# TensorE's loop over pairs of experts written out, in a hybrid mixer and mixture-of-experts block

## The chip, the cores and the metric

One core of one Trainium2 chip runs the whole kernel in one launch. The metric is device time in microseconds. Three timed runs of the kernel before gave 2426.46, 2414.66 and 2426.45 us, median 2426.45 us.

## The reference, cut to what matters

One layer on 512 tokens of width 2048: a token mixer, then a mixture of 32 experts of which each token uses two, then a final norm. The part that the change touches is the second one.

```python
def expert_block(args):
    xblk, e = args
    h = jax.nn.silu(xblk @ w_gate[e]) * (xblk @ w_up[e])   # 2048 -> 512, twice
    return h @ w_down[e]                                    # 512 -> 2048
yb = lax.map(expert_block, (xb, block_e))
y = jax.ops.segment_sum(yb.reshape(p, d) * buf_w[:, None], buf_tok, num_segments=n)
```

All numbers are float32. Every expert's weights (12 MB an expert, 384 MB in all) are read once.

## The kernel before, in words

Five engines run programs of their own and meet at semaphores. The first part (to some 1200 us) is the token mixer; its matmuls stand at L557 to L587, and TensorE runs it in loops of the device: L591 (2 passes), L614 (4 passes) and L623 (2 passes). A pass of L614 is 576 matmuls.

The second part handles the 32 experts in 16 pairs, here called units 0 to 15. The 128 columns of TensorE's array are cut into four strips of 32, so that two experts' small groups of tokens are multiplied side by side (`pair_product`, L682). Each unit does, on TensorE:

- `gate_up(u, p, l)` for l from 0 to 7 (L721): two 1 MB chunks of weights each, 32 matmul records of the trace;
- after l = 0, `turn_selection(u)` (L708): 12 small products;
- after l = 2, 3, 4 and 5, one quarter of `gather(u + 1)` (L691): 48 bf16 matmuls each, which collect the tokens of the next unit;
- `turn_hidden(u)` (L736): it waits for VectorE's product `hh`, transposes it, and waits again for the copy `ht`;
- `back(u)` (L765): four times `down` (L743, 32 matmul records each and two 1 MB chunks) and four times `combine` (L757, 8 matmuls, which wait for the additions into `h` on VectorE).

So a unit uses 24 chunks of 1 MB. They come through `ring`, eight slots of 1 MB, which the SyncE queue fills: a chunk is issued once the product that last used its slot is through (L289, semaphore `used`), and TensorE waits for it in `landed` (L718, semaphore `ring_in`).

The order on TensorE is written out by hand. Unit 0 is plain code (L794 to L807). Units 1 to 14 stand in a loop of the device, `pe.Fori` (L808), with 7 passes of two units each, since the gathered tokens alternate between two buffers `xg[0]` and `xg[1]`. Unit 15 is plain code again (L811), without a gather. In the loop the unit's number is a register value: the waits compare with values that depend on it, and the flag `s` is loaded from `shared_b` at a computed place (L776). ScalarE has a loop of two units a pass as well (L513), VectorE (L1192) and SyncE (L296) have loops of one unit a pass.

Of the kernel before, what the change touches and what calls it, by code (L numbers as in the profile page):

```python
# [26 lines left out]
def hybrid_block(nc, x, norm1_g, mixer_w, b_gate, conv_w, ln_v_g, ln_v_b, sgu_w, sgu_b,  # L27
                 norm2_g, router_w, router_b, expert_w, final_g, consts, out):
    _, N, D = x.shape
    W = ln_v_g.shape[1]  # L30
    G = sgu_w.shape[1]
# [9 lines left out]
    PAIRS = E // 2  # L41
# [25 lines left out]
    with ExitStack() as ctx:  # L67
        def sb(name, shape, dt=F32):
            return ctx.enter_context(nc.sbuf_tensor(name, shape, dt))
# [25 lines left out]
        shared_b, shared_r = sb("shared_b", [1, PAIRS], I32), sb("shared_r", [P, PAIRS])  # L95
# [442 lines left out]
        def _(pe):  # L538
# [52 lines left out]
            with pe.Fori(0, WB) as i:  # L591
                q = i * 3 * KC + Q_CONV
# [21 lines left out]
            with pe.Fori(0, DB) as i:  # L614
                for r in range(2):
                    q = i * 2 * (KC + WC) + (Q_MERGE + r * (KC + WC))
# [74 lines left out]
            def gather(u, first, last_kc):  # L691

                for kc in range(first, last_kc):
                    pe.wait_ge(sel_ready, u + 1)
                    pe.wait_ge(xg_done, u * (KT // 4) + (kc + 1))
                    for j in range(4):
                        k = 4 * kc + j
                        for n in range(NT):
                            for b in range(3):
                                last = nc.tensor.matmul(ps[:, 6 + kc % 2, j * P:(j + 1) * P], xb[:, b, n, k * P:(k + 1) * P],  # L700
                                                        selb[:, n], start=(n == 0 and b == 0), stop=(n == NT - 1 and b == 2))
                    last.then_inc(gat_done, 1)
# [5 lines left out]
            def turn_selection(u):  # L708

                added(u)  # L710
                pe.wait_ge(xg_done, (u + 1) * (KT // 4) + 2)
                for n in range(NT):
                    nc.tensor.transpose(ps[:, 6, n * P:(n + 1) * P], self_[:, n], ident)
                for n in range(NT):
                    last = nc.tensor.matmul(ps[:, 7, 0:3], self_[:, n], wc[:, n], start=(n == 0), stop=(n == NT - 1))  # L715
                last.then_inc(seltr_done, 1)
# [4 lines left out]
            def gate_up(u, p, l, s=None):  # L721

                landed(u, 2 * l)
                if s is not None:
                    landed(u, 2 * l + 1)
                kc = l // 2
                for j in range(EK):
                    first, end = kc == 0 and j == 0, kc == KX - 1 and j == EK - 1
                    if s is not None:
                        last = pair_product(l % 2, xg[p][:, EK * kc + j], l, j, s, first, end)  # L730
                    else:
                        last = nc.tensor.matmul(ps[:, l % 2], xg[p][:, EK * kc + j], ring[:, 2 * l % RING, j],
                                                start=first, stop=end)
                last.then_inc(used, 1)

            def turn_hidden(u):  # L736
                pe.wait_ge(h_done, u + 2)
                for j in range(EK):
                    last = nc.tensor.transpose(ps[:, 0, j * P:(j + 1) * P], hh[:, j * P:(j + 1) * P], ident)
                last.then_inc(htr_done, 1)  # L740
                pe.wait_ge(ht_ready, u + 1)
# [23 lines left out]
            def back(u, gathered, s=None):  # L765
                pe.wait_ge(selt_done, u + 1)
                down(u, 0, s)
                pe.wait_ge(xg_done, gathered * (KT // 4) + 2)
                for c in range(1, DX):
                    down(u, c, s)  # L770
                    combine(u, c - 1)
                combine(u, DX - 1)

            def pair_unit(u, p, more):

                s = pe.value_load(shared_b[0:1, bass.ds(u, 1)], min_val=0, max_val=1)  # L776
                gate_up(u, p, 0, s)
                turn_selection(u)
                gate_up(u, p, 1, s)
                for l in range(2, 2 * KX):  # L780
                    gate_up(u, p, l, s)
                    if more and l < 2 + KT // 4:
                        pe.wait_ge(selt_done, u + 1)
                        gather(u + 1, l - 2, l - 1)
                turn_hidden(u)
                back(u, u + 2 if more else u + 1, s)
# [18 lines left out]
            gather(1, 0, KT // 4)  # L805
            turn_hidden(0)
            back(0, 2, s0)  # L807
            with pe.Fori(0, PAIRS // 2 - 1) as w:  # L808
                for q in (1, 2):
                    pair_unit(w * 2 + q, q % 2, more=True)  # L810
            pair_unit(PAIRS - 1, 1, more=False)  # L811
            n_over = pe.value_load(over_n[0:1, 0:1], min_val=0, max_val=MAX_OVER - 1)
            with pe.If(n_over > 0):
                with pe.Fori(0, MAX_OVER - 1) as i:
                    with pe.If(i < n_over):
                        u = i + PAIRS
# [512 lines left out]
```

## Time and profile before

| | us |
|---|---|
| median of 3 runs | 2426.45 |
| lowest, highest run | 2414.66, 2426.46 |
| profiled execution | 2417.72 |
| its span, first to last instruction | 2416.0 |
| TensorE busy with matmuls | 2247.1 (93%) |
| VectorE, ScalarE, GpSimd busy | 507.8, 412.3, 524.2 |
| mean granted TensorE clock | 0.967 |

The times of the profile are those of one execution. "Granted clock" is the share of TensorE's full speed that it was given: 1.00 is 2.4 GHz and 0.50 is 1.2 GHz, and a value between them is a mixture over the stretch. In the page's slices the span is cut into 40 pieces of 60.4 us; units 1 to 15 lie in the last 18 of them.

### The profile page before, as it was taken

What the parts mean: (1) busy time and instruction counts of PE and PEld (TensorE: products, weight loads), DVE (VectorE), ACT (ScalarE), POOL (GpSimd) and SP (SyncE); (2) the same over time, 40 slices, a digit from 0 to 9 for tenths busy, and PEclk for the clock granted to TensorE, in tenths of its full rate; (3) what the DMA queues carried; (4) which work ended last, traced back from release to release, by engine and by line L of the source; (5) the groups of instructions that cost most, each with busy time, mean ns of one, the idle gap of its engine ahead of it and who ended that gap; (6) DMA issues with size and microseconds to landing.
All of it is one profiled execution on the core that took longest, in us unless ns stands there. A gap on an engine that the chain in (4) does not pass through costs nothing.

```text
span 2416.0 us, 37895 instructions
## 1 busy us (share of the span) xinstructions
PE 2247.1 (93%) x15322; PEld 1489.4 (62%) x15323; DVE 507.8 (21%) x884; ACT 412.3 (17%) x501; POOL 524.2 (22%) x218
## 2 busy tenths in 40 slices
PE   6999999999999999999859998989989898998995
PEld 5878788878888888888755444434444344444432
DVE  4042122100000000410251222222212222122224
ACT  4221122222222222211321000000000000000002
POOL 2444444434444444444230000000000000000000
PEclk9999999999999999999969999999999999999998
DMA  5322232223223322354108998989979899898996
GB/s 206 96 87 96 89 95 94 87 87 96 96 97 97 99 98 96 122 209 165 58 18 323 361 364 329 381 317 383 376 316 362 335 373 364 329 371 320 384 372 264
DMA packets 89727, 532.20 MB, mean 220 GB/s; under 512 B 10241, under 2 KB 11265, under 8 KB 38529
## 3 DMA queue, kind: packets, MB, share of 16 engines
q1 hardware_dynamic: 87408, 527.47, 57.6%
q10 hardware_dynamic: 2192, 2.75, 0.4%
q8 instruction: 115, 1.88, 0.3%
q14 instruction: 12, 0.09, 0.0%
HBM read 525.99 MB, written 4.19 MB: 219 GB/s over the span
## 4 chain that ended last, share of the span: by engine, by line
PE 91%; issue 3%; DVE 3%; ACT 1%; DMA 1%; DVEq 0%; SPq 0%; ACTq 0%
PE ps L688 29%; PE ps L567 12%; PE ps L568 12%; PE ps L569 12%; PE ps L700 7%; PE ps L584 4%; PE ps L586 4%; PE ps L585 4%; PE ps L762 3%; PE ps L763 2%; DMA ring<-in_expert_w_dram 1%; PE ps L650 1%; DVE h L1181 1%; PE ps L643 1%; PE ps L715 1%
## 5 line engine op out<-in xcount | busy, mean ns | idle before, releaser
L334 POOL TENSOR_TENSOR wl<-raw,wh 128x1024 fp32r<-128x1024 f32 x208 | 501.4, 2411 | 659.3 <-ACT wh L394 581.2
L688 PE MATMUL ps<-ring,xg 128*32 128x512 f32 (+1 forms) x4096 | 471.9, 606 | 45.7 <-issue 41.5
L567 PE MATMUL ps<-xh,wh 128*128 128x512 f32 x1024 | 400.6, 391 | 11.7 <-ACT sg L431 5.7
L568 PE MATMUL ps<-xl,wh 128*128 128x512 f32 x1024 | 400.0, 391 | 0.0
L569 PE MATMUL ps<-xh,wl 128*128 128x512 f32 x1024 | 399.9, 391 | 0.0
L688 PEld LDWEIGHTS ps<-ring,xg 128*32 128x32 f32 x4096 | 142.8, 111 | 306.1 <-issue 295.1
L394 ACT ACTIVATE wh<-raw 128x1024 fp32r<-128x1024 f32 x184 | 195.3, 1061 | 783.7 <-PE ps L569 678.6
L688 PE MATMUL ps<-ring,ht 128*32 128x512 f32 (+1 forms) x2048 | 243.4, 624 | 16.4 <-DVE ht L1170 15.9
L567 PEld LDWEIGHTS ps<-xh,wh 128*128 128x128 f32 x1024 | 193.2, 189 | 53.3 <-issue 12.0
L569 PEld LDWEIGHTS ps<-xh,wl 128*128 128x128 f32 x1024 | 193.2, 189 | 40.4
L568 PEld LDWEIGHTS ps<-xl,wh 128*128 128x128 f32 x1024 | 193.2, 189 | 40.1
L700 PEld LDWEIGHTS ps<-selb,xb 128*128 128x128 bf16 x3072 | 174.0, 99 | 56.0 <-issue 49.5
L700 PE MATMUL ps<-selb,xb 128*128 128x128 bf16 x3072 | 184.5, 221 | 6.4 <-DVE selb L1109 5.8
L688 PEld LDWEIGHTS ps<-ring,ht 128*32 128x32 f32 x2048 | 68.6, 114 | 163.0 <-issue 160.9
L1181 DVE TENSOR_TENSOR h<-h,ps 128x512 f32<-128x512 f32 x256 | 156.8, 679 | 0.0
L490 ACT ACTIVATE xg<-ps 128x512 f32<-128x512 f32 x64 | 38.2, 597 | 623.8 <-PE ps L700 623.8
L762 PE MATMUL ps<-yh,selt 128*128 128x512 f32 x256 | 112.2, 438 | 1.2
L1165 DVE SCALAR_TENSOR_TENSOR hh<-ps,wsl,sl 128x512 f32<-128x512 f32 x16 | 12.0, 751 | 469.4 <-PE ps L688 469.4
L763 PE MATMUL ps<-yl,selt 128*128 128x512 f32 x256 | 100.8, 394 | 0.0
L502 ACT ACTIVATE yh<-ps 128x512 fp32r<-128x512 f32 x64 | 38.3, 598 | 362.8 <-PE ps L688 362.8
L584 PE MATMUL ps<-wh,mh 128*128 128x512 f32 x256 | 99.6, 389 | 0.0
L585 PE MATMUL ps<-wl,mh 128*128 128x512 f32 x256 | 99.6, 389 | 0.0
(217 smaller groups left out, 1692.4 us busy)
## 6 DMA issues: line engine op xcount, KB each, us to landing
ring<-in_expert_w_dram SPq DMA_DIRECT2D x384, 1024.0 KB, 8.1
raw<-in_mixer_w_dram SPq DMA_DIRECT2D x208, 512.0 KB, 3.5
xnat<-in_x_dram SPq DMA_DIRECT2D x4, 1024.0 KB, 11.6
h<-in_x_dram SPq DMA_DIRECT2D x4, 1024.0 KB, 6.3
out_dram<-h SPq DMA_DIRECT2D x4, 1024.0 KB, 4.0
g1bc<-in_norm_g_dram SPq DMA_DIRECT2D x1, 1024.0 KB, 8.2
g2bc<-in_norm_g_dram SPq DMA_DIRECT2D x1, 1024.0 KB, 4.7
fgbc<-in_final_g_dram SPq DMA_DIRECT2D x1, 1024.0 KB, 17.6
```

The costliest lines, as they stand in the source:

```text
L334: nc.gpsimd.tensor_tensor(wl[:, s], raw[:, c], wh[:, s].bitcast(F32), ALU.subtract).then_inc(lo_done, 1)
L394: nc.scalar.activation(wh[:, c % SPLIT_SLOTS], raw[:, c % RAW_SLOTS], ACT.Copy).then_inc(hi_done, 1)
L567: nc.tensor.matmul(o, whi, ah[:, k], start=(k == 0), stop=False)
L568: nc.tensor.matmul(o, whi, al[:, k], start=False, stop=False)
L569: last = nc.tensor.matmul(o, wlo, ah[:, k], start=False, stop=(k == kts - 1))
L584: nc.tensor.matmul(o, xhi, wh[:, c % SPLIT_SLOTS, j], start=(k == 0), stop=False)
L585: nc.tensor.matmul(o, xhi, wl[:, c % SPLIT_SLOTS, j], start=False, stop=False)
L688: last = nc.tensor.matmul(ps[tile, bank], lhs[:, tile], w, start=first, stop=end, skip_group_check=True)
L700: last = nc.tensor.matmul(ps[:, 6 + kc % 2, j * P:(j + 1) * P], xb[:, b, n, k * P:(k + 1) * P], selb[:, n], start=(n == 0 and b == 0), sto ...
L762: nc.tensor.matmul(ps[:, 4 + n], selt[:, n], yh[:, c % 2], start=True, stop=False)
L763: nc.tensor.matmul(ps[:, 4 + n], selt[:, n], yl[:, c % 2], start=False, stop=True).then_inc(cb_done, 1)
L1181: nc.vector.tensor_tensor(hs, hs, ps[:, 4 + n], ALU.add).then_inc(add_done, 1)
```

## The change

On TensorE alone, the device loop over units 1 to 14 becomes a Python loop, so the 14 units are laid out one after the other in the program of the engine. The unit's number becomes a constant, and the flag is read at a constant place. No matmul, wait, buffer or transfer is added or taken away, and the other engines' programs stay as they are.

```diff
             def pair_unit(u, p, more):
 
-                s = pe.value_load(shared_b[0:1, bass.ds(u, 1)], min_val=0, max_val=1)
+                s = pe.value_load(shared_b[0:1, u:u + 1], min_val=0, max_val=1)
                 gate_up(u, p, 0, s)
...
             back(0, 2, s0)
-            with pe.Fori(0, PAIRS // 2 - 1) as w:
-                for q in (1, 2):
-                    pair_unit(w * 2 + q, q % 2, more=True)
+            for u in range(1, PAIRS - 1):
+                pair_unit(u, u % 2, more=True)
             pair_unit(PAIRS - 1, 1, more=False)
```

## Rows read from the trace of the kernel before

**Rows 1.** The page: engines' busy time, slices, instruction queue (packets, MB, share), the chain's shares.
```profile
PE 2247.1 (93%) x15322; PEld 1489.4 (62%) x15323; DVE 507.8 (21%) x884; ACT 412.3 (17%) x501; POOL 524.2 (22%) x218
...
PE   6999999999999999999859998989989898998995
...
DMA  5322232223223322354108998989979899898996
...
q8 instruction: 115, 1.88, 0.3%
...
PE 91%; issue 3%; DVE 3%; ACT 1%; DMA 1%; DVEq 0%; SPq 0%; ACTq 0%
```

**Rows 2.** Who waited, TensorE, 1343 to 2340: us in total, times, longest.
```profile
PE ps L688 <- issue: 41.2, 14, 7.0
PE ps L688 <- DVE ht L1170: 14.4, 14, 1.1
PE ps L739 <- DVE hh L1165: 12.2, 14, 0.9
```

**Rows 3.** The chain that ended last (start us, us, what): a boundary with the jump.
```profile
1474.56 6.71 issue
1481.26 5.42 PE ps L688 x32
```

**Rows 4.** The same chain: boundary inside a pass (units 3, 4), and before unit 15.
```profile
1549.45 0.33 issue
1549.78 3.75 PE ps L688 x32
...
2334.71 0.34 issue
```

**Rows 5.** The same chain: first `down` of units 0 to 4, 6, 7, 13, 14.
```profile
1314.69 7.07 PE ps L688 x64
...
1381.49 8.77 PE ps L688 x64
...
1449.93 8.77 PE ps L688 x64
...
1526.51 7.07 PE ps L688 x64
...
1593.28 8.77 PE ps L688 x64
...
1736.42 7.07 PE ps L688 x64
...
1812.15 8.77 PE ps L688 x64
...
2243.39 7.07 PE ps L688 x64
...
2310.06 8.77 PE ps L688 x64
```

**Rows 6.** Windows: us, busy (x) of PE, PEld, DVE, ACT, POOL, clock, DMA share, GB/s.
```profile
1343.00:1411.00 68.00, 65.76 (x622) 30.41 (x621) 16.71 (x35) 5.38 (x9) 0.00 (x0) 0.97 0.93 370
1411.00:1474.00 63.00, 61.08 (x585) 28.45 (x585) 14.55 (x32) 5.38 (x9) 0.00 (x0) 0.97 0.97 373
1474.00:1482.00 8.00, 1.29 (x6) 0.47 (x10) 2.16 (x4) 0.00 (x0) 0.00 (x0) 0.75 0.54 223
1482.00:1488.00 6.00, 6.00 (x46) 3.06 (x39) 0.00 (x0) 0.00 (x0) 0.00 (x0) 0.77 0.07 11
2340.00:2366.00 26.00, 23.91 (x222) 7.44 (x225) 2.94 (x13) 0.60 (x1) 0.00 (x0) 1.00 1.00 406
```

**Rows 7.** Windows, same columns: three passes of the mixer's loop L614 and their jumps.
```profile
500.00:1020.00 520.00, 520.00 (x2296) 430.58 (x2295) 48.61 (x36) 129.80 (x135) 228.39 (x95) 1.00 0.30 95
```

**Rows 8.** Who waited, 2340 to 2390 (unit 15); then the tile `ring`: issue to landing.
```profile
PE ps L688 <- DMA ring<-in_expert_w_dram: 2.5, 3, 1.7
```
```profile
DMA to landing us min/median/max: 4.7/8.1/15.8
```

## The prediction

> **What bounds the kernel now.** I read the page first. TensorE is busy 93% of the span and carries 91% of the chain that ended last; VectorE has 21%, ScalarE 17%, GpSimd 22% [rows 1]. Then the slices: in the last 18, where the pairs of experts run, TensorE shows 8 and 9 in turn, and the DMA engines 8 and 9 too [rows 1]. So two resources are near their end there: whatever time TensorE gets back must be matched by weights that come sooner. The third view is who waited on TensorE through units 1 to 14. Only three releasers stand there: VectorE's two steps ahead of the second half of each unit, about 1 us each, once a unit, and 41.2 us of "issue" in 14 pieces, of which one is 7.0 us long. No DMA is among them [rows 2]. "Issue" means that nothing the profile shows was waited for. The fourth view, the chain in order of time, says where these pieces lie: one at each boundary of two units. Six are long, and they are those where the loop goes back: after units 2, 4, 6, 8, 10 and 12 (the first is [rows 3]; the six share what the others leave of the 41.2, 38.6 us, 6.4 each). The other eight, within a pass or at the loop's end after unit 14, are about 0.33 us [rows 4].
>
> **The jump's price, worked out twice.** First by the boundary itself. With the jump it is 6.71 us of nothing, and then the first 32 matmuls of the next unit take 5.42 us [rows 3]; without it, 0.33 and 3.75 us [rows 4]. The difference is 6.38 + 1.67 = 8.05 us. The second term is the clock: over the 8 us of the stall the granted clock was 0.75 and over the 6 us behind it 0.77 [rows 6], so the engine, which had run at 2.4 GHz, was at 1.2 GHz for part of them.
>
> Second by the spacing of units, which leaves nothing out. I take the start of the first `down` of each unit. Without a jump between, and with 7.07 us for that `down`, the next one starts 66.80 us later (unit 0 to 1) 66.77 us (unit 3 to 4) or 66.67 us (unit 13 to 14) [rows 5]. There are six such pairs, with a mean of 66.73. Some units spend 8.77 us on the same 64 matmuls [rows 5]; the next start is then 68.44 us later (unit 1 to 2, no jump), 1.70 us more. This is a drop of the clock as well: the page's clock for all of unit 1 is 0.97 [rows 6], and it comes behind the two short waits for VectorE. From unit 0's `down` to unit 14's are 2310.06 - 1314.69 = 995.37 us, 14 spacings [rows 5]. Seven of the units at their start (1, 2, 4, 7, 8, 10, 12) have the drop. What is left for six jumps is 995.37 - 14 x 66.73 - 7 x 1.70 = 49.2 us, or 8.2 us each. The two ways agree; I take 49.2.
>
> **What the change removes.** Six jumps back on the chain: -49.2 us. The waiting stretch has no other work on TensorE behind it, so all of it lies on the path. That it is the jump follows from the places: the same code (a unit's tail and the next one's head) runs across the eight other boundaries for 0.33 us. A page of the Trainium skill bears on it: Runtime: NRT & Kernel Launch, section Instruction fetch mechanics, says that a taken branch whose target isn't among the instruction pages held costs a fetch by DMA before the engine goes on. The stalls at these places agree with that rule. Another rule speaks against the gain: the skill's page Advanced Engine Details and Errata, section Control Flow Timing, gives about 108 ns for a compare-and-branch. By that figure six jumps are worth 0.65 us, the clock would not fall, and the changed kernel would take 2417.1 us; the price on the spot, 8.2 us, contradicts it here.
>
> The trace has jumps of the cheap kind too. In the stretch from 500 to 1020 us the loop L614 goes back three times, a pass being 576 matmuls, and TensorE is busy 520.00 of 520 us [rows 7]. So a jump can cost nothing that shows; either because the pass is shorter (two units are 1244 matmul records, by the 622 of unit 1, [rows 6]) or because matmuls are still queued while the engine's sequencer fetches. At the pair boundary nothing is queued, as each `combine` waits for VectorE. Both reasons leave the price in the pair loop as measured; they bear on rival 2.
>
> **What it adds.** Six more copies of the two units, thus program to fetch. The loop's fetches are not saved now: 115 packets of the instruction queue for 30,645 recorded instructions of TensorE are 266 instructions a packet, and their 1.88 MB are 61 bytes for each executed one [rows 1], so the passes are already read anew for the most part. I cost the added fetching at 0. The bounds: 0 from the straight parts (no unexplained gap inside a unit, [rows 2]), and one jump's price for each packet that is late. 1.88 MB are 0.3% of the DMA time [rows 1]; no weight is moved noticeably by them.
>
> **What it changes in passing.** Waits against constants instead of register values, and the flag at a fixed place: the boundary into unit 15, whose number is a constant already, takes what the others take (0.34 us of issue, [rows 4]). So 0, with 14 x 0.33 = 4.6 us as the most that could be won. Nothing is moved past another queue; SyncE, ScalarE and VectorE keep their own loops.
>
> **What is late next: the weights.** A unit uses 24 chunks of 1.049 MB, 25.2 MB. At 66.73 us a unit they must come at 377 GB/s, at 68.43 us at 368. In the two unstalled stretches they came at 370 and 373 GB/s with a DMA share of 0.93 and 0.97; in unit 15, where TensorE gathers nothing and runs ahead, 406 GB/s at share 1.00 [rows 6], and only there it waited for weights, 2.5 us in three pieces [rows 8]. At 406 a unit needs 62.0 us, so 4.7 us of each unit are spare. During a stall the engines fall to 0.07 [rows 6], since all eight slots are full; so the stalls let the ring fill up. But it is not needed: the first chunk for a unit is issued when the last unit's first `down` is through, some 16 us ahead of its use (1458.70 to 1474.56, [rows 3, 5]), and lands in 8.1 us as a median, 15.8 at most [rows 8]. Units 0, 1, 2 and 13, 14, 15 run two boundaries without a jump between, with no wait for weights at either. Cost 0; the upper bound is unit 15's 2.5 us in each of 14 units, 35 us.
>
> **The clock drops.** A jump also shifts the moments of the units. Of the eight boundaries without a jump, seven were followed by a unit with the 1.70 us drop; of the six with one, only one (unit 6 to 7, [rows 5]). Unit 1 and 2 drop both, with nothing between them [rows 5]. Without jumps I expect 7/8 of 14, thus 12 units with the drop in place of 8: +4 x 1.70 = +6.8 us. The bounds are none (-13.6) and all 14 (+10.2).
>
> **The sum** against the profiled execution: 2417.72 - 49.2 + 6.8 = 2375.3 us. The median of the runs lies 8.7 us above the profiled execution and the lowest run 3.1 below it. I have no row for what separates the runs; that it is the number of drops (7 x 1.70 = 11.9 against 11.8) is a guess. If so, the changed kernel's runs are at most 2378.7, as I have counted nearly all. I take 2376 us.
>
> **The rivals.**
> 1. The weights become the bound. For it: share 0.93 to 0.97 and no more pauses in which the ring fills. Against it: 4.7 us to spare in a unit, and no wait for weights in units 1 to 14. Price: 2.5 us a unit, 35 us in all, with 8 drops as now: 2417.7 - 49.2 + 35 = 2403.5 us. Chance 0.05.
> 2. The change does not do what it says: it is not TensorE's jump that stalls, but something that comes round every two units. For it: L614's jumps cost nothing [rows 7], and ScalarE's loop goes back at the same units. Against it: at a unit's head TensorE waits for `ring_in` alone, and ScalarE's last product is long through. Time unchanged, 2418 (to 2426 as the median). Chance 0.05. The rule of Control Flow Timing in the Trainium skill would give the same time.
> 3. Slower: a straight program whose next part is not fetched in time. The place is inside each unit, while the DMA engines are at 0.95; a fetch that isn't covered leaves TensorE without instructions and costs what a jump costs, 8.2 us. A unit is 622 matmul and 621 load records [rows 6], so the 14 units are 14 x 1243 / 266 = 65 packets; from 6 late ones, one in eleven, the gain is gone. With one in each unit: 2417.7 - 49.2 + 14 x 8.2 = 2483 us. Against it: each pass today crosses 9 such packets in a row between jumps with no gap [rows 2]. The Trainium skill, same page and section, calls the crossing of a block mostly hidden. Chance 0.03.
>
> **How the numbers follow.** The forecast (jumps gone, nothing in their place) has 0.87. Its own range goes from no drops, 2354.9, to all drops with the 8.7 us by which a median stood above its profile, 2387.4. The three rivals hold 0.13. I cut the low end a little, as few units drop only if the pattern turns round, and give 2358 to 2390. A measurement of this kernel can tell about 0.5%, 12 us, from no change: against 2426.45 faster is below 2414.3. Forecast and rival 1 are faster: 0.92. Rival 2 is the same, and part of rival 3 with six late packets: 0.05. Slower 0.03.
>
> **What the profile of the changed kernel would show.** Jump: no piece of "issue" above 0.4 us on TensorE in units 1 to 14, and 14 x 0.33 = 4.6 us in all, where 41.2 stood; the first 32 matmuls of each unit in 3.75 us. Weights: no wait of TensorE for `ring` but in unit 15, and 367 to 377 GB/s in each unit. Fetch: 115 packets of the instruction queue, give or take ten. Drops: 12 of the units 1 to 14 with 8.77 us in the first `down`. Clock: mean granted clock over units 1 to 14 up at the six places. The prediction is wrong if a gap of some us stands at fixed distances of instructions (rival 3), if "issue" stays at every second boundary (rival 2), or if short waits for `ring` appear in every unit (rival 1).

## The result, and the profile after

The changed kernel takes 2348.03 us (median of 4 runs, 2346.17 to 2350.37), the kernel before 2420.79 us in the same comparison (4 runs). The ratio is 0.970, with a 95% interval of 0.9666 to 0.9734. I had predicted 2376 us and a range of 2358 to 2390: the direction was right, the gain was larger than the range allowed. The profiled execution of the changed kernel took 2350.37 us, with a span of 2348.6 us; before it was 2416.0.

The page of the changed kernel: engines' busy time, the slices of TensorE and the DMA engines, and the instruction queue [against rows 1].

```profile
PE 2223.1 (95%) x15322; PEld 1482.9 (63%) x15322; DVE 507.8 (22%) x884; ACT 412.2 (18%) x501; POOL 525.2 (22%) x218
...
PE   6999999999999999999985999999999999999995
...
DMA  5223222222322332245303799999999999999996
...
q8 instruction: 103, 1.69, 0.3%
```

TensorE's slices no longer swing between 8 and 9. The same work has 24.0 us less of busy time (2247.1 to 2223.1), so part of the gain is matmuls that ran at a higher clock, not idle time that went away. The program's fetches fell from 115 packets to 103.

Who waited on TensorE in units 1 to 14 (us in total, times, longest) [against rows 2]:

```profile
PE ps L739 <- DVE hh L1164: 12.3, 14, 0.9
PE ps L688 <- DVE ht L1169: 11.0, 14, 0.8
PE ps L762 <- DVE h L1180: 2.3, 14, 0.2
PE ps L688 <- issue: 0.2, 1, 0.2
```

The 41.2 us of issue are 0.2. The wait for `ht` fell too, from 14.4 to 11.0 us. The chain in order of time (start us, us, what): a boundary of two units, then the quiet stretch of unit 1 [against rows 3 and 4]. "Quiet stretch" is the piece of each unit from VectorE's `hh` to the first `down`, in which TensorE does nothing but four transposes, 0.67 us.

```profile
1405.57 0.03 issue
1405.60 3.75 PE ps L688 x32
```
```profile
1380.36 0.76 DVE hh L1164
...
1381.16 0.67 PE ps L739 x4
...
1381.86 0.70 DVE ht L1169
1382.56 0.04 issue
1382.60 1.47 PE ps L688 x9
```

In the kernel before, the last issue of that stretch was longer; the same view of unit 3:

```profile
1523.99 0.76 DVE hh L1165
...
1525.49 0.70 DVE ht L1170
1526.20 0.32 issue
1526.51 1.49 PE ps L688 x11
```

From the start of `hh` to the first `down` it is now 1382.60 - 1380.36 = 2.24 us (2.24 to 2.25 in all 14 units); before it was 1526.51 - 1523.99 = 2.52 us, and 2.42 to 2.60 over the 14 units. The first `down` itself, units 0, 1 and 14 [against rows 5]. Its 64 records are the first two calls of `down`, which stand together:

```profile
1316.38 7.07 PE ps L688 x64
...
1382.60 7.07 PE ps L688 x64
...
2244.51 7.07 PE ps L688 x64
```

All fourteen take 7.07 us: not one drop of the clock, where eight had it. That the slow ones are the clock shows in windows of the kernel before, with the columns of rows 6: unit 1's `down` at a granted clock of 0.81, thus in part at 1.2 GHz, and unit 3's at 1.00.

```profile
1381.49:1390.26 8.77, 8.77 (x65) 2.48 (x65) 0.69 (x1) 0.60 (x1) 0.00 (x0) 0.81 0.90 354
1526.51:1533.58 7.07, 7.07 (x65) 2.11 (x65) 0.69 (x1) 0.60 (x1) 0.00 (x0) 1.00 0.98 389
```

The spacing in the changed kernel is (2244.51 - 1316.38) / 14 = 66.30 us. Windows of unit 1 and of unit 15, with the columns of rows 6:

```profile
1344.00:1410.00 66.00, 64.14 (x623) 30.17 (x623) 16.71 (x35) 5.38 (x9) 0.00 (x0) 1.00 0.96 382
...
2272.00:2298.00 26.00, 23.64 (x218) 7.55 (x221) 2.94 (x13) 0.60 (x1) 0.00 (x0) 1.00 1.00 405
```

The clock is 1.00 in both, and in 1344 to 2298 us as a whole; the weights keep up at 382 GB/s. TensorE waits for them in unit 15 alone, 2.8 us.

**Where the 67.4 us of span went.** From unit 0's first `down` to unit 14's: 995.37 before, 928.13 after, 67.24 us less. Seven drops are 11.9 of it. Each unit without a drop or a jump is 66.73 - 66.30 = 0.43 us shorter, 6.0 us in 14. The rest is 49.3 us for six jumps; it is a remainder, by the same sum as in the prediction, and the register kernel below measures it on its own. Ahead of unit 0's `down` the changed kernel is 1.69 us later, behind unit 14's it is 1.8 us shorter (unit 14 had a drop).

### The profile page after: what moved, and what is told of

The parts are those of the page before. It is cut to its first block, busy times and chain, and to the rows that moved or that the text cites. A ratio compares the mean times of both kernels' runs of the same rounds, so it can differ in the third digit from the quotient of the medians.

```text
span 2348.6 us, 37550 instructions
## 1 busy us (share of the span) xinstructions
PE 2223.1 (95%) x15322; PEld 1482.9 (63%) x15322; DVE 507.8 (22%) x884; ACT 412.2 (18%) x501; POOL 525.2 (22%) x218
## 3 DMA queue, kind: packets, MB, share of 16 engines
q8 instruction: 103, 1.69, 0.3%
## 4 chain that ended last, share of the span: by engine, by line
PE 92%; DVE 3%; issue 2%; ACT 1%; DMA 1%; DVEq 0%; SPq 0%; ACTq 0%
PE ps L688 29%; PE ps L567 12%; PE ps L568 12%; PE ps L569 12%; PE ps L700 8%; PE ps L584 4%; PE ps L585 4%; PE ps L586 4%; PE ps L762 3%; PE ps L763 2%; DMA ring<-in_expert_w_dram 1%; PE ps L650 1%; DVE h L1180 1%; PE ps L643 1%; PE ps L715 1%
## 5 line engine op out<-in xcount | busy, mean ns | idle before, releaser
L688 PE MATMUL ps<-ring,xg 128*32 128x512 f32 (+1 forms) x4096 | 460.3, 594 | 5.0 <-DMA ring<-in_expert_w_dram 2.4
L688 PE MATMUL ps<-ring,ht 128*32 128x512 f32 (+1 forms) x2048 | 229.9, 594 | 13.0 <-DVE ht L1169 12.5
L688 PEld LDWEIGHTS ps<-ring,ht 128*32 128x32 f32 x2048 | 61.7, 110 | 152.9 <-issue 136.6
L586 PE MATMUL ps<-wh,ml 128*128 128x512 f32 x256 | 99.6, 389 | 0.0
```

The lines of the kernel that those rows point to most:

```text
L586: last = nc.tensor.matmul(o, xlo, wh[:, c % SPLIT_SLOTS, j], start=False, stop=(k == KT - 1))
L688: last = nc.tensor.matmul(ps[tile, bank], lhs[:, tile], w, start=first, stop=end, skip_group_check=True)
```

## The experiments

Two things were open: whether the stalls are program fetch at the jump, and why the drops went away altogether. For the second there were two theories. "Quiet stretch": TensorE is nearly idle from the last gate product to the first `down`, and how long it is so decides on the drop. "Stalls": the stalls bring the drops about. Where a span is given below it is that of the profiled execution, and so are the counts of drops; before is 2416.0, after 2348.6. "Register work" is the computing of wait values in registers. The kernel before had medians of 2416.8, 2417.1 and 2415.6 us in the three comparisons.

**The loop kept, with a prefetch hint.**

```diff
-            with pe.Fori(0, PAIRS // 2 - 1) as w:
+            with nc.Fori(0, PAIRS // 2 - 1, engines=[mybir.EngineType.PE], hint_back_edge=True) as w:
```

> The kernel before, its loop over pairs kept, with one prefetch hint for the jump at the head of each pass. Theory 'fetch': the six stalls are the fetch of the jump's target, so the hint takes away the long pieces of issue (6 x 6.4 us and the slow matmuls behind). What is left then is a loop without stalls that still computes its wait values in registers, spacing 66.73 us without a drop of the clock. Of the drops there are two theories. 'Quiet stretch': a unit drops because the stretch ahead of its first down lasts 2.45 us with register work (2.27 us in the written-out kernel); then drops stay, 7 to 14 of them, and the span is 2416.0 - 49.2 + (-1.7 to +10.2) = 2365 to 2377 us. 'Stalls': the drops are an after-effect of the stalls; then there are none and the span is 2416.0 - 49.2 - 13.6 = 2353 us. If the stalls are not a fetch, all stays at 2416 us.

Median 2371.18 us, ratio 0.980 (0.9778 to 0.9829), span 2366.7 us. The chain at the first jump, and two of the five starts of a `down` of 8.77 us (the others are at 1449.79, 1719.87 and 1989.63 us):

```profile
1474.44 0.89 issue
1475.33 3.76 PE ps L688 x32
```
```profile
1381.27 8.77 PE ps L688 x64
...
2125.47 8.77 PE ps L688 x64
```

One hint instruction turns the 6.7 us into 0.9 and keeps the clock up, with the same jump taken. So the jump stalls because its target has to be fetched. (The hint needs another call for the loop, `nc.Fori`; that call without the hint was not run.) Five units still drop, without any stall: the theory "stalls" is wrong as it stands. Five is fewer than the seven I had as the least.

**The written-out kernel with wait values in registers.** A register `w` that holds zero is added to the unit's number, so each wait value and the flag's place are computed as in the loop, with no jump.

```diff
-            with pe.Fori(0, PAIRS // 2 - 1) as w:
-                for q in (1, 2):
-                    pair_unit(w * 2 + q, q % 2, more=True)
+            pe.wait_ge(warm_ready, 1)
+            w = pe.value_load(zero[0:1, 0:1], min_val=0, max_val=1)
+            for q in range(1, PAIRS - 1):
+                pair_unit(w + q, q % 2, more=True)
```

> The written-out kernel, but the unit's number is a constant plus a register that holds zero, so that every wait value and the flag's place are computed in registers as in the loop, with no jump. Register work is expected to cost 66.73 - 66.30 = 0.43 us a unit, 6 us in 14. 'Quiet stretch': the drops come back, 7 to 14 of them, span 2348.6 + 6 + (12 to 24) = 2367 to 2379 us. 'Stalls': no drops, span 2355 us.

Median 2366.84 us, ratio 0.980 (0.9764 to 0.9832), span 2363.9 us. Starts of the first `down`, with `hh` of unit 9:

```profile
1381.26 8.69 PE ps L689 x64
1449.56 7.07 PE ps L689 x64
...
1913.85 0.76 DVE hh L1168
...
1916.27 8.77 PE ps L689 x64
...
2258.35 8.76 PE ps L689 x64
```

Register work alone brings the drops back: seven (unit 1 and units 9 to 14), with a spacing of 66.6 to 66.7 us without them. The quiet stretch is 2.43 us in all but one unit. This is the step that the prediction had missed, put back by itself. The kernel also weighs the jumps alone, as it computes the same wait values as the loop: from unit 0's `down` to unit 14's it takes 2258.35 - 1313.74 = 944.61 us, with six drops on the way where the kernel before has seven. So six jumps are 995.37 - 944.61 - 1.70 = 49.1 us.

**The same with work in the quiet stretch.** To the kernel above, 12 bf16 matmuls are added behind the last gate product and 8 behind the transposes; their results are read by nobody.

```diff
+                pe.wait_ge(y_split, u * DX + 1)
+                for j in range(12):
+                    nc.tensor.matmul(ps[:, 2, 0:P], ones, ones, start=True, stop=True)
                 pe.wait_ge(h_done, u + 2)
...
                 last.then_inc(htr_done, 1)
+                for j in range(8):
+                    nc.tensor.matmul(ps[:, 2, 0:P], ones, ones, start=True, stop=True)
                 pe.wait_ge(ht_ready, u + 1)
```

> The written-out kernel with wait values computed in registers (as e3_straight_registers), and with 20 small bf16 matmuls a unit, 12 behind the last gate product and 8 behind the transposes, whose results nobody reads: they lie in the waits for hh and ht and shorten no wait. 'Quiet stretch': TensorE's idleness ahead of the first down is what lets the clock fall, so filling it takes all drops away although the register work is there: no down of 8.77 us, spacing 66.7 us, span 2348.6 + 6 = 2355 us, the clock as in the written-out kernel. 'Register work itself' (the drop comes from how instructions are issued): six or more drops stay, 2364 us. If the small matmuls stand in the way of the transposes, each unit gets longer by up to 0.5 us.

Median 2356.01 us, ratio 0.9735 (0.9709 to 0.976), span 2353.7 us. The chain at unit 1:

```profile
1380.39 0.76 DVE hh L1173
...
1382.60 0.23 issue
1382.83 7.07 PE ps L689 x64
```

The quiet stretch of unit 1 as a window, in the register kernel and in this one (behind the length stands TensorE's busy time):

```profile
1378.74:1381.26 2.52, 0.66 (x4) 0.42 (x5) 1.44 (x2) 0.00 (x0) 0.00 (x0) 0.98 1.02 432
```
```profile
1380.39:1382.83 2.44, 1.82 (x25) 1.49 (x24) 1.44 (x2) 0.00 (x0) 0.00 (x0) 1.00 1.02 423
```

The first `down` comes as late as in the register kernel (2.43 us behind `hh` in all units), the register work is there, but TensorE is busy for 1.82 us in between, and no unit drops. So what counts is TensorE's idleness in that stretch, not the way instructions are issued. The page TensorE: Matmul & The Clock Gate of the Trainium skill, section What's actually happening, describes the clock as set by how busy the array has been; this pair of kernels agrees, with seven drops against none.

**The same work in the loop that stalls, and in the loop with the hint.**

> The kernel before with its loop and its six jumps, and the 20 unread bf16 matmuls a unit of e5_registers_filler in the waits ahead of the first down. 'Quiet stretch': the eight drops of the clock go, 8 x 1.7 = 13.6 us, and the stalls stay: span 2402 us, no down of 8.77 us. 'Stalls make the drops': they stay with the stalls, span 2416 us.

> The loop with the prefetch hint (e1_loop_hint, 2366.7 us with five drops) and the same unread matmuls. 'Quiet stretch': 5 x 1.7 = 8.5 us less, span 2358 us: a loop within 10 us of the written-out kernel, the rest being register work (6 us) and 0.8 us at each jump. 'Stalls make the drops': with the stalls already gone nothing changes, 2367 us.

With the stalls: median 2407.07 us, ratio 0.9976 (0.9964 to 0.9988), span 2400.7 us, against 2402 expected. The chain's long pieces there, in order of time:

```profile
1380.51 7.07 PE ps L688 x64
...
1470.20 6.58 issue
```

All six stalls (6.33 to 6.69 us) and no slow `down` in any unit. But the profiled execution is the fastest of ten: the median fell by 8.5 us (2415.6 to 2407.1) where 13.6 were forecast, and the other runs have granted clocks of 0.967 to 0.975 where this one has 0.974. Whether some of the others still drop isn't shown. With the hint: median 2365.1 us, ratio 0.9793 (0.9777 to 0.981), span 2362.2 us, no drop either; 2358 was expected. In that kernel one gap of 3.32 us stands 20 matmuls into unit 15, behind the loop's end, which the hint's kernel without the filler doesn't show. Its cause was not looked into; two gaps like it stand behind jumps in the kernel with extra loops below.

**The order of the waits.** The wait for `ht` is put behind the waits for `ring` and `y_split`, in the loop and in the written-out kernel.

```diff
                 last.then_inc(htr_done, 1)
+
+            def hidden_ready(u):
                 pe.wait_ge(ht_ready, u + 1)
...
                 pe.wait_ge(y_split, u * DX + (c + 1))
+                if c == 0:
+                    hidden_ready(u)
```

> The kernel before with its loop and its six jumps; in front of the first down the wait for ht is moved behind the other waits and the register work, so the quiet stretch gets shorter by up to 0.2 us. The stalls stay in both theories. 'Quiet stretch': the eight drops go, span 2416.0 - 13.6 - 14 x 0.2 = 2400 us. 'Stalls': the drops stay at about eight, span 2413 us.

> The written-out kernel with the same move of the wait for ht behind the other waits. The waits are constants, and the stretch has 0.04 us of issue left, so both theories expect no more than 0 to 1 us: span 2348 us, no drops. It tells whether the order of waits is worth anything by itself.

In the loop it is nearly nothing: median 2413.39 us, ratio 0.9977 (0.996 to 0.9995), span 2409.0, five drops in place of eight with a stretch of 2.34 us. Both theories missed there: the drops neither stayed nor went. In the written-out kernel it costs 9.8 us of span and 13 us in the median: median 2361.11 us, ratio 0.9757 (0.9727 to 0.9787), span 2358.4. Its chain:

```profile
1514.73 7.07 PE ps L688 x64
...
1578.74 0.76 DVE hh L1168
...
1581.08 8.77 PE ps L688 x64
```

Here the same five waits in another order make the stretch 2.34 us in place of 2.25, and six units drop. The written-out kernel of the change is thus close to drops: 0.09 us more in each unit, and six drops of 1.70 us are lost to the clock. Which units drop depends on more than the length: at 2.34 and 2.43 us some do and some don't, at 2.25 us none did, in 14 units. What else decides was not found.

**How long a loop may be.** The written-out kernel with six extra loops of two passes, each of n bf16 matmuls that serve only to be timed, between units. A pass ends with a wait for its own last matmul.

```diff
+            sizes = {2: 60, 4: 400, 6: 800, 8: 1000, 10: 1100, 12: 1400}
             for u in range(1, PAIRS - 1):
                 pair_unit(u, u % 2, more=True)
+                if u in sizes:
+                    with pe.Fori(0, 2) as z:
+                        for t in range(sizes[u]):
+                            last = nc.tensor.matmul(ps[:, 0, 0:P], ones, ones, start=True, stop=True)
+                        last.then_inc(again, 1)
+                        pe.wait_ge(again, z + (u - 1))
```

> The written-out kernel with six extra loops of two passes each behind units 2, 4, 6, 8, 10 and 12, so one jump back each; a pass is 60, 400, 800, 1000, 1100 or 1400 bf16 matmuls (twice as many records of TensorE), and ends with a wait for its own last matmul, so nothing is queued at the jump. The extra matmuls are there only to be timed. Theory 'the jump itself': each of the six jumps shows a gap of some us. Theory 'fetch of what is no longer held': the short bodies jump within 0.5 us, and from some length on (by the mixer's free jumps at 1152 records and the stalls at 2488, between the two) the gap is 1 us or more.

> As e6_loops_of_sizes, with passes of 500, 550, 600, 650, 700 and 750 matmuls (1000 to 1500 records of TensorE) in the extra loops, between 400 (a jump in 0.48 us) and 800 (3.72 us). The extra matmuls are there only to be timed. If the jump's price is a step at a length of program held, the small ones show 0.5 us and the larger ones 3.5 to 4 us, with the step above 576, the mixer's free pass; if the price grows with length, the gaps rise evenly from 0.5 to 3.7 us.

Each kernel was run once, and has one jump of each size. The chain at the jumps of 400, 800, 1100 and 1400 matmuls a pass, first kernel (1000 took 3.64 us), and at two gaps that follow:

```profile
1634.16 0.48 issue
...
1835.42 3.72 issue
...
1839.69 2.79 issue
...
2334.98 4.04 issue
...
2613.92 3.93 issue
...
2618.73 2.15 issue
```

60 matmuls took 0.48 us as well. The second kernel, 500 to 750 a pass, shows 0.48 to 0.50 us at all six. The last one, and the page's instruction queue:

```profile
2519.57 0.48 issue
```
```profile
q8 instruction: 133, 2.18, 0.3%
```

So it is a step, between 750 and 800 matmuls, 1500 and 1600 records of TensorE: below it a jump costs 0.5 us, above it a gap of 3.6 to 4.0 us. With 800 and 1400 matmuls a second gap comes 7 and 13 matmuls behind the jump, so those two jumps cost 6.5 and 6.1 us in all; why the other two have none is open. The packets say the same as the gaps. The second kernel runs 15,000 records of TensorE more than the written-out one and fetches 30 packets more (133 against 103), 500 records a packet where the prediction had 266: its second passes ran without being fetched again. The first runs 19,040 more and fetches 80 packets more (183), 238 a packet: there the second passes, nearly all of them long, were fetched again.

The body of the pair loop is 2488 records, on the far side; the mixer's loop L614 with 1152 is on the near one, so its jumps need no fetch [rows 7]. There not even the 0.48 us show; that they lie behind queued matmuls, of which the extra loops have none, was not tried. The Trainium skill's Runtime: NRT & Kernel Launch, section Instruction fetch mechanics, has 2048 instructions for this engine's store; the step measured here is lower, and for a loop that is the number to go by. In the pair loop the jump is a single gap of 6.0 to 7.0 us, where the first gap here is 4 at most; the DMA engines there are still busy with weights when the stall begins, and were not in these, but that this is the reason was not tried.

**The loop turned, so that it ends in the middle of a unit.**

```diff
+            first_part(1, 1, True)
+            with pe.Fori(0, PAIRS // 2 - 2) as w:
+                second_part(w * 2 + 1, 1, True)
+                pair_unit(w * 2 + 2, 0, more=True)
+                first_part(w * 2 + 3, 1, True)
+            second_part(PAIRS - 3, 1, True)
+            pair_unit(PAIRS - 2, 0, more=True)
```

> The kernel before with its loop of two units, turned so that its end lies in the middle of a unit, behind gate product 3 and the gather's second quarter, where TensorE's sequencer runs ahead of the array; five jumps in place of six. Theory 'queued matmuls cover the fetch': the idle time at a jump falls from 6.4 us by what is queued, to 0 to 4 us, the clock stays up, and the span is 2416 - 6 x 8.2 + 5 x (0 to 4) = 2367 to 2387 us, plus or minus the drops. Theory 'nothing covers it': five gaps of 6.4 us with slow matmuls behind, span 2408 us.

Median 2419.15 us, ratio 0.9996 (0.9975 to 1.0016), span 2416.4. The first jump:

```profile
1493.47 2.79 PE ps L700 x48
1496.26 6.16 issue
1502.42 5.29 PE ps L688 x32
```

Five gaps of 6.16 to 7.52 us: nothing covers them, though 80 matmuls stand straight ahead of the jump. The load of the flag at the head of the second part isn't the reason, as it stands in the middle of unit 2 as well, without a jump, and leaves no gap there. So of the two explanations that I gave for L614's free jumps, queued matmuls have no support here for a jump that must fetch. There is one stall fewer, but the gaps are longer than the 6.4 us of the loop before, and units 5 to 12 drop. Units 13 and 14, which are plain code in this kernel, have a quiet stretch of 2.25 us and don't; the twelve others have 2.52 us, and units 1 to 4 of them don't drop either.

**A version that beats both.** In the written-out kernel the last quarter of the gather is laid into the quiet stretch, half ahead of the transposes and half behind; ScalarE's copy of it goes behind its silu.

```diff
+            def turn_hidden(u, fill=False):
+                if fill:
+                    gather(u + 1, 3, 4, (0, 1))
                 pe.wait_ge(h_done, u + 2)
...
+                if fill:
+                    gather(u + 1, 3, 4, (2, 3))
                 pe.wait_ge(ht_ready, u + 1)
```

> The written-out kernel with work moved into the quiet stretch: the gather's last quarter goes half between the last gate product and the transposes and half between the transposes and the wait for ht (24 bf16 matmuls, 1.4 us, each); the first three quarters follow products 3, 4 and 5, and ScalarE copies the last quarter after its silu. The waits for hh (0.88 us) and ht (0.79 us) in 14 units are then behind work. If the weights keep up, up to 14 x 1.7 = 24 us less, span 2325 us, no drops; the weights must then come at 390 GB/s, so if they don't, short waits for ring appear and it is between 2325 and 2349 us.

Median 2320.09 us, ratio to the kernel before 0.9583 (0.9558 to 0.9608), span 2325.0 us as expected; the profiled execution is the slowest of its four. Unit 1 by window, and who waited in units 1 to 14:

```profile
1386.00:1450.00 64.00, 63.81 (x628) 30.54 (x624) 16.72 (x35) 5.21 (x9) 0.00 (x0) 1.00 0.97 392
```
```profile
PE ps L689 <- DMA ring<-in_expert_w_dram: 2.0, 2, 1.4
```

TensorE is busy in 63.81 of 64 us, a unit takes 64.2 to 64.3 us, none drops, and the weights come at 392 GB/s with a DMA share of 0.97. The first waits for weights inside units 1 to 14 appear, 2.0 us in two pieces: what is late next is there now.

## Why the prediction was wrong, point by point

- **What bounds it:** right. TensorE was the bound and still is.
- **The jump's price, 49.2 us:** right. The register kernel puts it at 49.1 us, and the hint and the extra loops show that the fetch is the cause. The split in rows was read a little wrong: the other eight pieces of issue are 0.21 to 0.34 us, 2.0 in all, and not 0.33 each, so the six jumps have 39.2 us of issue, 6.5 each.
- **What the change adds, cost 0:** right. No gap inside a unit; 103 packets in place of 115. I had expected 115 within ten, so the fetches fell by more than I allowed.
- **Wait values as constants, cost 0 with 4.6 us as the most:** mis-sized. It is 6.0 us. At the boundary the issue went from 0.25 us in the mean of the eight to 0.04, which is some 3 us in 14 units and inside the bound that I had named (4.6); but I took 0 from the boundary into unit 15. That one shows 0.34 us [rows 4] and lies behind the loop's end. The register kernel, whose unit 14 has the same waits in registers and no loop, shows 0.05 us there: so the 0.34 are the end of the loop, and no example of a boundary with constants. The other part lies ahead of the first `down`, 0.18 to 0.35 us a unit or some 3 us, where I hadn't looked at all. The wait for VectorE's additions at the unit's last `combine` takes some 1.3 us of it back (0.17 us a unit for 0.06 to 0.08).
- **The weights, cost 0:** right, 382 GB/s in unit 1 and no wait.
- **The clock drops, +6.8 us:** this is the step that failed. It measured -11.9 us between the two `down`s, -13.6 with unit 14's. I had counted that seven of eight boundaries without a jump were followed by a drop, and took this as a property of a boundary without a jump. It hangs on TensorE's idleness in the quiet stretch, which lasted 2.42 us and more in every one of the 14 units of that trace, as all had register work there. The hinted loop and the register kernel, without stalls, drop in five and seven of their units, so even at the old length 12 was too many; and the change shortened the stretch to 2.25 us, where none drops. Both parts of it were in the trace: the last issue ahead of `down` was 0.23 to 0.40 us, and the diff made every wait value a constant. I had priced that edit at one place only. My lower bound, no drops, was 2354.9 us, and I then raised it to 2358. The profiled execution lies 4.5 us below even the first, by the register work. Why seven of the eight drops fell behind boundaries without a jump stays open.
- **The sum:** the prediction's terms were -49.2 and +6.8, against -49.3, -13.6 and -6.0 measured. Against the sum, 2375.3, the profiled execution is 24.9 us lower: 20.4 by the drops and 6.0 by the register work, less 1.7 us by which it came late to unit 0's `down`. The median is 28 us below the forecast, as it lies 2.3 us below its profiled execution and not above it.
- **The rivals:** none came. Weights as the bound, stalls that stay, and late fetches would each have shown in rows that are empty. What the third rival draws on, that crossing a block is mostly hidden, is in the section Instruction fetch mechanics of the Trainium skill's Runtime: NRT & Kernel Launch; the trace agrees, with no gap inside a unit.
- **The guess on the scatter of the runs:** not shown. For it: the changed kernel's four runs lie within 4.2 us, the register kernel's within 12.4. Against it: the loop with the small matmuls shows no drop in its profiled execution, and its ten runs scatter by 14.4 us.

## What to carry to other kernels

A device loop on TensorE is cheap as long as a pass is short (here up to 1500 matmul and load records) and costs 3.6 to 8 us a jump beyond that; a prefetch hint at the head of the pass removes most of it, writing the loop out removes all of it and the register work of the waits too. Look at every place where an edit shortens or lengthens what the engine does between two waits, not only at the place it is meant for: 0.09 us more in each quiet stretch made the difference here between no unit and six whose next 64 matmuls took 8.77 in place of 7.07 us. And a quiet stretch is best filled with work that is there anyway: that gave 28 us more than the change in the medians, 23.6 in the spans.

## What the runs showed of the hardware that I had not expected

- Five waits ahead of one matmul cost 0.09 us more or less by their order alone (stretch 2.34 against 2.25 us).
- TensorE's jump has a step in its price between 1500 and 1600 records a pass: 0.48 us below, 3.6 to 6.5 us above, a second gap included.
- 20 small matmuls, of which nobody reads a result, a unit took 10.2 us of span off the register kernel (2363.9 to 2353.7; medians 2366.8 to 2356.0), though they shorten no wait: the gain is the clock. Off the loop they took 8.5 us in the median (2415.6 to 2407.1) and 15.3 in the spans of the two profiled executions.
